# Logarithms before a group's gelu, and exponents masked before the expert search, in the attention mixers

## The chip, the cores and the metric

The kernel runs as one program on one core of a Trainium2 chip. The metric is the time of one execution on the device in microseconds; less is better. Times are medians of repeated runs of the same program. The names of the engines in the profile are: PE (TensorE, matrix multiplications), DVE (VectorE), ACT (ScalarE), POOL (GpSimd, which here issues the gathers), SP (SyncE, which here issues the loads of weights).

## The reference, cut to what matters

Two layers over 256 tokens of 1024 features, all in float32. Layer 0 mixes tokens with a short gated convolution, layer 1 with stick-breaking attention; each layer then has an expert part (PEER).

```python
# stick-breaking attention, per head, queries in blocks of 128
z = einsum('bhqd,bhkd->bhqk', q_blk, k) * scale
causal = k_pos[None, :] < q_pos[:, None]
log_not = where(causal, log_sigmoid(-z), 0.0)
after = cumsum(log_not, axis=3, reverse=True) - log_not
w = where(causal, exp(log_sigmoid(z) + after), 0.0)
out = einsum('bhqk,bhkd->bhqd', w, v)

# PEER, per chunk of 128 tokens and head (8 heads)
s1, i1 = top_k(s[:, :, 0], 16); s2, i2 = top_k(s[:, :, 1], 16)
cand = s1[..., :, None] + s2[..., None, :]        # 256 sums
top_s, top_c = top_k(cand, 16)                    # 16 experts for each token
gate = softmax(top_s)
act = gelu(einsum('chkd,cd->chk', u_tbl[idx], xc))
out = einsum('chk,chkd->cd', gate * act, v_tbl[idx])
```

Every token picks 16 experts for each of 8 heads and reads a row of 1024 numbers from each of two tables (U and V) for each: 537 MB in all, gathered from HBM.

## The kernel before, in words

Each engine has its own instruction stream, written out in order in the kernel; semaphores join them. There is no scheduler: the order is that of the Python code of each engine's block.

The experts' work is cut into 64 groups: 2 layers x 2 chunks of 128 tokens x 8 heads x 2 groups of 8 experts. The number n counts heads over the whole kernel (32), g is the group of the head. For a group:

- GpSimd gathers eight U rows for each of the 128 tokens (`gather_u`, L675), row j as soon as the dot product of the group before has left buffer j, and then eight V rows (`gather_v`, L682), each pair as soon as TensorE has used the pair before it. All gathers stand in one queue: U of a group, V of it, U of the next.
- VectorE multiplies and sums each U row with the token's vector (`dot_group`, L1820, eight instructions), waits for gelu and makes the coefficients (`coefficients`, L1835 and L1837).
- ScalarE makes gelu of the eight sums and then eight diagonal matrices from the coefficients (`weigh`, L1338 and L1346). It also makes the exponentials of the gates (`gates`, L1331).
- TensorE multiplies the diagonals with the V rows and adds to `sums` in PSUM (`combine`, L967).

In the first group of a head, VectorE then looks for the 16 experts of the next head (`find_experts`, L1765 to L1799 and L1722); GpSimd waits for its result. `step` is the first group of a head with that search, `second_group` is the other.

The attention of chunk c (c = 0, 1) is cut into pieces and laid between the 16 groups of eight heads. Each engine has a function `mixer_slot(c, t)`, called after the group of slot t. Mixer 0 (c = 0) runs beside the heads n = 8 to 15, mixer 1 beside n = 16 to 23. In mixer 1 each query block has keys of two chunks, so its tiles have twice the columns. The attention heads come in four batches j = 0 to 3. For a batch:

- TensorE makes the logits z into PSUM banks 2 and 3 (`logits`, L1011) at the end of the even slot before: t = 2, 4, 6, 8.
- ScalarE makes log(1 + exp(-|z|)) (`logs`, L1360 to L1367: Abs, Exp, Ln, after loading the table of functions that holds them).
- VectorE adds max(z, 0) and masks it (`softplus`, L1885 and L1889), t = 3, 5, 7, 9.
- TensorE adds the sums over later keys onto z (`exponents`, L1021 to L1026), same slot.
- VectorE takes min(z, 0) and masks it (`exponent`, L1895 and L1897), t = 4, 6, 8, 10.
- ScalarE makes exp of it (`weights`, L1372), TensorE multiplies with the values (`heads_out`, L1038) in the same slot.

Between these, ScalarE reads TensorE's banks of projections, queries and scores (L1274), each waiting until the bank is filled, strictly in the order in which the banks were filled. ScalarE changes between three tables of functions: one for gelu, one for the gates' exponential and the weights, one for the logarithms; each change is an ACT_TABLE_LOAD.

Of the kernel before, what the change touches and what calls it, by code (L numbers as in the profile page):

```python
# [43 lines left out]
def trunk(nc, x, norm_mix, norm_ffn, conv_w_in, conv_kernel, conv_w_out, norm_kv, w_kv,  # L44
# [354 lines left out]
    with ExitStack() as ctx:  # L399
# [857 lines left out]
        def _(act):  # L1257
# [162 lines left out]
            def heads_made(c, j):  # L1420
                read(("heads", c, j), headT[c][:, 2 * j:2 * j + 2, :], two_tiles)
# [10 lines left out]
            def mixer_slot(c, t):  # L1432

                if t == 0:
                    nc.scalar.preload_act_table_set("natural_log_exp_and_others")
                    norm_sums("kv", c)
                if t == 1:
                    key_made(c, 0)
                    qry_made(c, 0)
                    key_made(c, 0, "turned")  # L1440
                    qry_made(c, 0, "turned")
                if t == 2:
                    values_made(c, c)
                    key_made(c, 1)
                if t == 3:
                    key_made(c, 1, "turned")
                if t in (3, 5, 7, 9) and (c, t) != (1, 9):
                    if t == 5:
                        if c == 1:
                            heads_made(c, 0)  # L1450
                        keys_made(c)
                        if c == 0:
                            heads_made(c, 0)
                    logs(c, (t - 3) // 2)
                if c == 0:
                    if t == 3:
                        qry_made(c, 1)
                        qry_made(c, 1, "turned")
                    if t == 5:
                        keys_made(c, "turned")  # L1460
                        qrys_made(c)
                else:
                    if t == 3:
                        values_made(c, 0)
                        qry_made(c, 1)
                    if t == 4:
                        qry_made(c, 1, "turned")
                    if t == 5:
                        pair_queried(0, 2)
                        keys_made(c, "turned")  # L1470
                        pair_turned(0, 2)
                if t == 6 and c == 0:
                    qrys_made(c, "turned")
                if t == 7 and c == 0:
                    heads_made(c, 1)
                if t == 8 and c == 0:
                    values_made(c, 1)
                if t == 9:
                    if c == 0:
                        turned_subkeys(1, [0])  # L1480
                    else:
                        pair_queried(0, 3)
                    heads_made(c, 2)
                    if c == 1:
                        logs(c, 3)
                        pair_turned(0, 3)
                if t == 10 and c == 0:
                    turned_subkeys(1, [1, 2])
                if t in (4, 6, 8, 10):
                    weights(c, (t - 4) // 2)  # L1490
                if t == 6 and c == 1:
                    qrys_made(c)
                    heads_made(c, 1)
                    qrys_made(c, "turned")
                if t == 11:
                    if c == 0:
                        turned_subkeys(1, [3])
                    heads_made(c, 3)
                if t == 12:
                    if c == 0:  # L1500
                        gain_made(c)
                    nc.scalar.preload_act_table_set("natural_log_exp_and_others")
                    norm_sums("ffn1", c)
                    turned_norm("ffn1", c, ffnT)
                if t == 13:
                    pair_queried(c, 0)
                    pair_turned(c, 0)
                if t == 14 and c == 1:
                    gain_made(c)
                if t == 15:  # L1510
                    pair_queried(c, 1)
                    pair_turned(c, 1)
# [78 lines left out]
            for c in range(CH):  # L1591
                for t in range(SLOTS):
                    n = HEADS * (1 + c) + t // GROUPS
                    if t == 0:
                        if c == 0:
                            asked_scored(*SCORED[SLOTS - 1])
                        else:
                            pair_scored(0, 1)
                    fetch_first(c, t)
                    weigh(n, n % 2, t % GROUPS)  # L1600
                    if t % GROUPS == 0:
                        gates(n + 1, 1 - n % 2)
                    mixer_slot(c, t)
# [30 lines left out]
        def _(dve):  # L1634
# [209 lines left out]
                norm_stream(*norm)  # L1844
                dot_group(n, b, g, range(GROUP // 2, GROUP))

            def step(n, b, chunk, at, layer, look=True, scored=None, norm=None):

                opens = n % HEADS == 0
                if opens:  # L1850
                    near(chunk)
                if norm:
                    group_around(norm, n, b, 0)
                else:
                    dot_group(n, b, 0)
                if opens:
                    add_chunk(n - 1, 1 - chunk)
                coefficients(n, b, 0)
                if scored:
                    wait_read(dve, *scored)  # L1860
                if look:
                    find_experts(n + 1, at, 1 - b, layer)
# [39 lines left out]
            def mixer_slot(c, t):  # L1902

                if t == 0:
                    norm_stream("kv", c)
                if t == 1:
                    turned_norm("kv", c, [(kvT, 2 * KT), (mixT, KT)])
                if t in (3, 5, 7, 9):
                    softplus(c, (t - 3) // 2)
                if t in (4, 6, 8, 10):  # L1910
                    exponent(c, (t - 4) // 2)
                if t == 12:
                    for half in range(2):
                        wait_filled(dve, "out", c, half)
                        at = h[:, c, half * 512:(half + 1) * 512]
                        nc.vector.tensor_tensor(at, bank_of("out", c, half), at, ALU.add).then_inc(bank_read["dve"], 1)
                    norm_stream("ffn1", c)
# [83 lines left out]
            for c in range(CH):  # L2001
                chunk = 1 - c
                for t in range(SLOTS):
# [2 lines left out]
                    b = n % 2  # L2006
                    if t % GROUPS == 0:
                        if hd + 1 < HEADS:
                            step(n, b, chunk, n + 1 - NH * c, c,
                                 scored=("scoring", 0, (hd + 1) // 2) if c else ("scored0", 1, (hd + 1) // 2))  # L2010
                        else:
                            step(n, b, chunk, n + 1 - NH, 1, scored=("scoring", c, 0))
                    else:
                        second_group(n, b, chunk)
# [62 lines left out]
```

## Time and profile before

| what | value |
| --- | --- |
| time, median of 3 runs | 1666.34 us (1660.64 to 1667.68) |
| the profiled execution's own time | 1660.09 us |
| its span, first to last instruction | 1658.3 us |
| busy: PE, DVE, ACT, POOL | 62%, 62%, 23%, 59% of the span |
| read from HBM | 605.59 MB, 366 GB/s over the span |
| expert gathers on the DMA engines | 83.9% of their span |
| weights and other loads on them | 12.0% |
| granted TensorE clock | 0.816 of full speed |

A busy share says how long an engine had an instruction running; no engine is near its whole span here, and the DMA engines are. A row of the timeline reads: start and duration in us, engine, source line, operation, what is written and read, the form, how many in a row, and in brackets how long the engine was idle before it and what ended that. "remote" and "issue" mean that the profile names no instruction of this program that ended the idle time. A row of waits has the engine and line that waited, what it waited for, the total in us, how often, and the longest.

### The profile page before, as it was taken

To read this page: it belongs to the slowest core of one execution; us is meant where nothing else is said; L and a number is where in the kernel's file an instruction comes from. 1 tells how busy PE (TensorE), PEld (TensorE's weight loads), DVE (VectorE), ACT (ScalarE), POOL (GpSimd) and SP (SyncE) were. 2 spreads that over 40 slices of the span, in tenths; PEclk is the share of its full clock that TensorE was granted. 3 is DMA by queue.
4 is the path that set the end of the run, shared out by engine and by line. 5 is a ranking of instruction groups with operands and counts; after the bars stand their busy time and mean duration, and the time that the engine had idled before them with its cause. 6 is when DMAs were issued, how large, how long until landed. Compare 5 with 4: busy or idle time off the path is not lost.

```text
span 1658.3 us, 13591 instructions
## 1 busy us (share of the span) xinstructions
PE 1034.1 (62%) x4216; PEld 479.9 (29%) x4216; DVE 1028.5 (62%) x2716; ACT 387.2 (23%) x920; POOL 973.1 (59%) x1041
## 2 busy tenths in 40 slices
PE   9987676665736576637754576856667664433344
PEld 8974332221213232212211233323222221110011
DVE  3447666675767466566767555556767677477663
ACT  1111222222222133222322123232222222111112
POOL 0045566666666566666566554456566666666664
PEclk9988898888967888878787788878878877777777
DMA  9588899999999999999999899899899999999997
GB/s 332 179 315 310 331 403 410 373 388 387 383 371 363 391 403 407 390 408 403 408 403 403 325 370 376 321 356 351 326 404 409 362 374 372 381 360 370 369 378 291
DMA packets 194636, 607.57 MB, mean 366 GB/s; under 512 B 17596, under 2 KB 44292, under 8 KB 194564
## 3 DMA queue, kind: packets, MB, share of 16 engines
q0 software_dynamic: 147456, 536.94, 83.9%
q1 hardware_dynamic: 46976, 69.73, 12.0%
q8 instruction: 33, 0.54, 0.1%
q14 instruction: 39, 0.32, 0.1%
q10 hardware_dynamic: 132, 0.04, 0.0%
HBM read 605.59 MB, written 1.05 MB: 366 GB/s over the span
## 4 chain that ended last, share of the span: by engine, by line
DVE 22%; another core or an unknown queue 17%; issue 17%; PE 14%; POOL 14%; DMA 9%; ACT 6%; DVEq 0%; POOLq 0%; ACTq 0%
DVE rows L1820 10%; POOL rows L682 7%; POOL rows L675 7%; PE sums L967 6%; DMA rows<-in_peer_u,expert 5%; PE banks L783 5%; DMA rows<-in_peer_v,expert_v 5%; DVE coef L1837 2%; ACT soft_diag L1346 2%; PE sums L792 1%; ACT L1338 1%; DVE picked L1795 1%; DVE find L1791 1%; DVE find L1782 1%
## 5 line engine op out<-in xcount | busy, mean ns | idle before, releaser
L967 PE MATMUL sums<-rows,soft_diag 128*64 128x512 f32 x2048 | 570.9, 705 | 447.3 <-ACT soft_diag L1346 243.6
L682 POOL DMA_INDIRECT rows<-in_peer_v,expert_v x512 | 487.2, 952 | 432.4 <-PE sums L967 191.4
L1820 DVE SCALAR_TENSOR_TENSOR rows<-rows,xn_near 128x1024 f32<-128x1024 f32 x512 | 604.3, 1218 | 161.6 <-DMA rows<-in_peer_u,expert 99.8
L675 POOL DMA_INDIRECT rows<-in_peer_u,expert x512 | 483.2, 944 | 238.7 <-issue 147.1
L967 PEld LDWEIGHTS sums<-rows,soft_diag 128*64 128x64 f32 x2048 | 163.4, 161 | 831.7 <-issue 565.7
L1346 ACT ACTIVATE soft_diag<-stacked,coef 128x64 f32<-128x64 f32 x512 | 150.2, 340 | 280.5 <-DMA rows<-in_peer_v,expert_v 151.5
L1338 ACT ACTIVATE gelu<-dots 128x8 f32<-128x8 f32 x64 | 13.3, 208 | 394.2 <-DVE rows L1820 218.9
L1837 DVE SCALAR_TENSOR_TENSOR coef<-gelu,gate_inv,gate 64x4 f32<-64x4 f32 x256 | 56.5, 221 | 57.7 <-ACT gelu L1338 47.6
L799 PE MATMUL banks<-wring,xT 128*128 128x512 f32 x160 | 73.3, 606 | 3.4 <-issue 3.4
L1835 DVE RECIPROCAL gate_inv<-gate_sum 128x1 f32<-128x1 f32 x32 | 5.2, 163 | 107.7 <-ACT gelu L1338 63.4
L1274 ACT ACTIVATE scores<-banks 128x512 f32<-128x512 f32 (+1 forms) x48 | 24.8, 520 | 195.4 <-remote 139.3
L1885 DVE SCALAR_TENSOR_TENSOR soft_diag<-banks,soft_diag 128x512 f32<-128x512 f32 (+1 forms) x8 | 7.7, 958 | 79.1 <-ACT soft_diag L1367 56.3
L783 PE MATMUL banks<-xT,rows 128*128 128x128 f32 x448 | 51.5, 276 | 2.2 <-issue 1.4
L1338 ACT ACT_TABLE_LOAD x40 | 51.3, 1283 | 0.7
L783 PEld LDWEIGHTS banks<-xT,rows 128*128 128x128 f32 x448 | 50.6, 192 | 2.9 <-issue 1.6
L1722 DVE TENSOR_SCALAR expert_v<-expert_f 64x8 uint32<-64x8 f32 x128 | 24.7, 193 | 29.1 <-issue 27.9
L1820 DVE DVE_READ_ACCUMULATOR rows<-rows,xn_near 128x1 f32 x512 | 42.1, 82 | 0.0
L799 PEld LDWEIGHTS banks<-wring,xT 128*128 128x128 f32 x160 | 30.2, 194 | 40.6 <-issue 40.0
L1331 ACT ACT_TABLE_LOAD x31 | 39.8, 1283 | 0.5
L799 PE MATMUL banks<-wring,gain_ffnT 128*128 128x512 f32 x64 | 35.0, 700 | 2.3 <-issue 1.6
L1781 DVE MAX8 top<-find 128x8 f32<-128x256 f32 x31 | 13.3, 428 | 34.1 <-remote 32.4
L799 PE MATMUL banks<-wkept,xT 128*128 128x512 f32 x64 | 29.2, 599 | 3.4 <-issue 3.4
(230 smaller groups left out, 1002.2 us busy)
## 6 DMA issues: line engine op xcount, KB each, us to landing
wring<-in_w_kv SPq DMA_DIRECT2D x14, 1024.0 KB
rows<-in_peer_u,expert POOLq DMA_INDIRECT x512
rows<-in_peer_v,expert_v POOLq DMA_INDIRECT x512
wkept<-in_peer_w_query SPq DMA_DIRECT2D x8, 1024.0 KB
rows<-in_conv_w_in SPq DMA_DIRECT2D x7, 1024.0 KB, 12.0
wring<-in_peer_w_query SPq DMA_DIRECT2D x7, 1024.0 KB
wring<-in_attn_w_q SPq DMA_DIRECT2D x7, 1024.0 KB
wkept<-in_conv_w_out SPq DMA_DIRECT2D x4, 1024.0 KB
```

The costliest lines, as they stand in the source:

```text
L675: nc.gpsimd.indirect_dma_start(u_row[j], None, u_table, bass.IndirectOffsetOnAxis(ap=expert[n % 2][:, k:k + 1], axis=0)).then_inc(u_landed ...
L682: nc.gpsimd.indirect_dma_start(v_row[j], None, v_table, bass.IndirectOffsetOnAxis(ap=expert_v[n % 2][:, k:k + 1], axis=0)).then_inc(v_land ...
L783: last = nc.tensor.matmul(bank[:, s * tokens:(s + 1) * tokens], w[:, k, s * P:(s + 1) * P], xt[:, k, :], start=(k == 0), stop=(k == KT - 1))
L799: last = nc.tensor.matmul(bank, xt[:, kh * KT // 2 + k, :], w[:, k, :], start=(kh == 0 and k == 0), stop=(kh == 1 and k == KT // 2 - 1), s ...
L967: last = nc.tensor.matmul(sums[side * HP:(side + 1) * HP, half, :], diag[:, g * GROUP + j, :], v_row[j][:, half * 512:(half + 1) * 512], s ...
L1274: nc.scalar.activation(dst, view(banks[:, fills[n][1], :]), ACT.Copy, scale=scale).then_inc(bank_read["act"], 1)
L1331: nc.scalar.activation(gate[b][:], top[b][:], ACT.Exp, bias=negmax[:, b:b + 1], accum_out=gate_sum[:, b:b + 1]).then_inc(gate_done, 1)
L1338: nc.scalar.activation(gelu[b][:, ks], dots[b][:, ks], ACT.Gelu).then_inc(gelu_done, 1)
L1346: nc.scalar.activation(diag[:, k, :], stacked[:], ACT.Copy, scale=coef[b][:, k:k + 1]).then_inc(diag_ready, 1)
L1722: last = nc.vector.tensor_scalar(expert_v[b][to, rows], expert_f[tokens, ks], float(layer * EXPERTS), None, ALU.add)
L1820: nc.vector.scalar_tensor_tensor(out=u_row[j], in0=u_row[j], scalar=1.0, in1=xn_near[:, :, :].rearrange("p a d -> p (a d)"), op0=ALU.mult, ...
L1837: last = nc.vector.scalar_tensor_tensor(out=coef[b][to, rows], in0=gelu[b][tokens, ks], scalar=gate_inv[tokens, b:b + 1], in1=gate[b][toke ...
```

## The change

Three things move; no operation of the mathematics is added or left out.

- ScalarE: `logs(c, j)` goes out of `mixer_slot`, where it stood behind the slot's gelu and diagonals and behind some bank reads. It stands now ahead of `weigh` in slots 3, 5, 7 and 9 of both mixers.
- VectorE: `exponent(c, j)` goes out of `mixer_slot`, where it stood behind the expert search. It stands now inside `step`, behind the coefficients and ahead of the search.
- Because of the new order of functions on ScalarE, eight of its ACT_TABLE_LOADs are gone (87 before, 79 now).

```diff
@@ ScalarE, mixer_slot
-                if t in (3, 5, 7, 9) and (c, t) != (1, 9):
-                    if t == 5:
-                        if c == 1:
-                            heads_made(c, 0)
-                        keys_made(c)
-                        if c == 0:
-                            heads_made(c, 0)
-                    logs(c, (t - 3) // 2)
+                if t == 5:
+                    if c == 1:
+                        heads_made(c, 0)
+                    keys_made(c)
+                    if c == 0:
+                        heads_made(c, 0)
@@
                     heads_made(c, 2)
                     if c == 1:
-                        logs(c, 3)
                         pair_turned(0, 3)
@@ ScalarE, the loop over the slots
                     fetch_first(c, t)
+                    if t in (3, 5, 7, 9):
+                        logs(c, (t - 3) // 2)
                     weigh(n, n % 2, t % GROUPS)
@@ VectorE, step
                 coefficients(n, b, 0)
+                if attention:
+                    exponent(*attention)
                 if scored:
                     wait_read(dve, *scored)
                 if look:
@@ VectorE, mixer_slot
-                if t in (4, 6, 8, 10):
-                    exponent(c, (t - 4) // 2)
@@ VectorE, the loop over the slots
-                            step(n, b, chunk, n + 1 - NH * c, c,
+                            step(n, b, chunk, n + 1 - NH * c, c, attention=(c, (t - 4) // 2) if t in (4, 6, 8, 10) else None,
```

ScalarE in slots 3 and 4 of mixer 1, before. `soft_diag` holds both the attention's tile (forms of 1024) and the diagonals (128x64); `value`, `keyT` and `scores` are bank reads.

```order
L1274 ACTIVATE keyT<-banks 128x2x128
L1338 ACT_TABLE_LOAD
L1338 ACTIVATE gelu<-dots 128x8
L1346 ACTIVATE soft_diag<-stacked,coef 128x64 x8
L1274 ACTIVATE keyT<-banks 128x2x128
L1364 ACT_TABLE_LOAD
L1365 ACTIVATE soft_diag<-banks 128x1024
L1366 ACTIVATE soft_diag<-soft_diag 128x1024
L1367 ACTIVATE soft_diag<-soft_diag 128x1024
L1274 ACTIVATE value<-banks 128x512
L1274 ACTIVATE scores<-banks 128x256
L1338 ACT_TABLE_LOAD
```

The same place now:

```order
L1274 ACTIVATE keyT<-banks 128x2x128
L1364 ACT_TABLE_LOAD
L1365 ACTIVATE soft_diag<-banks 128x1024
L1366 ACTIVATE soft_diag<-soft_diag 128x1024
L1367 ACTIVATE soft_diag<-soft_diag 128x1024
L1338 ACT_TABLE_LOAD
L1338 ACTIVATE gelu<-dots 128x8
L1346 ACTIVATE soft_diag<-stacked,coef 128x64 x8
L1274 ACTIVATE keyT<-banks 128x2x128
L1274 ACTIVATE value<-banks 128x512
L1274 ACTIVATE scores<-banks 128x256
L1338 ACTIVATE gelu<-dots 128x8
```

The load and the three operations of the logarithms moved ahead of gelu, and the gelu of slot 4 (last row) has no load of its own any more.

VectorE in slot 4 of mixer 1, before, from the end of the expert search on (`expert`, `expert_v`) to the next group's dot products (`dots`):

```order
L1797 SCALAR_TENSOR_TENSOR expert_f<-picked 128x16
L1799 TENSOR_SCALAR expert<-expert_f 128x16
L1722 TENSOR_SCALAR expert_v<-expert_f 64x8 x4
L1895 TENSOR_SCALAR soft_diag<-banks 128x2x256
L1897 SCALAR_TENSOR_TENSOR soft_diag<-banks,hide 128x256 x2
L1820 SCALAR_TENSOR_TENSOR rows,dots<-rows,xn_near 128x1024 x8
```

The same slot now, around the start of the search (`side_v`); line numbers of the changed kernel are up to one off:

```order
L1834 RECIPROCAL gate_inv<-gate_sum 128x1
L1836 SCALAR_TENSOR_TENSOR coef<-gelu,gate_inv,gate 64x4 x4
L1896 TENSOR_SCALAR soft_diag<-banks 128x2x256
L1898 SCALAR_TENSOR_TENSOR soft_diag<-banks,hide 128x256 x2
L1764 MAX side_v<-scores 128x8 x2
```

The exponents' three instructions moved from behind the search to in front of it.

## Rows read from the trace of the kernel before

**Rows 1.** The page, part 3: DMA queue, kind, packets, MB, share

```profile
q0 software_dynamic: 147456, 536.94, 83.9%
```

**Rows 2.** Busy us and count by engine in stretches, clock, DMA share, GB/s

```profile
640.00:760.00 120.00, 69.54 (x249) 25.80 (x248) 79.53 (x221) 36.02 (x79) 74.50 (x79) 0.79 1.03 402
...
917.00:1194.00 277.00, 189.06 (x712) 90.29 (x710) 157.94 (x412) 73.46 (x154) 149.72 (x158) 0.82 0.92 343
...
1290.00:1650.00 360.00, 168.59 (x594) 51.74 (x592) 230.53 (x590) 72.59 (x186) 234.64 (x249) 0.74 0.96 368
```

**Rows 3.** Waits of the whole span: who, for whom, us, times, longest

```profile
DVE soft_diag L1885 <- ACT soft_diag L1367: 56.3, 6, 15.4
...
DVE soft_diag L1885 <- issue: 22.9, 2, 12.0
```

**Rows 4.** Waits from 915 to 1195 us, mixer 1

```profile
POOL rows L682 <- PE sums L967: 83.5, 13, 14.5
...
DVE gate_inv L1835 <- ACT gelu L1338: 52.8, 4, 17.9
...
PE banks L1021 <- DVE soft_diag L1889: 3.9, 1, 3.9
```

**Rows 5.** Timeline of ScalarE, mixer 1, slots 3 and 4

```profile
973.12 0.38 ACT L1274 ACTIVATE keyT<-banks 128x256 f32<-128x256 f32 x1 [3.06 <-remote]
973.52 1.28 ACT L1338 ACT_TABLE_LOAD   x1
974.81 0.21 ACT L1338 ACTIVATE gelu<-dots 128x8 f32<-128x8 f32 x1
...
979.60 1.02 ACT L1365 ACTIVATE soft_diag<-banks 128x1024 f32<-128x1024 f32 x1
...
981.75 1.06 ACT L1367 ACTIVATE soft_diag<-soft_diag 128x1024 f32<-128x1024 f32 x1
...
1004.86 1.28 ACT L1338 ACT_TABLE_LOAD   x1
1006.15 0.21 ACT L1338 ACTIVATE gelu<-dots 128x8 f32<-128x8 f32 x1
```

**Rows 6.** Timeline of VectorE and ScalarE, mixer 1, slot 4

```profile
1016.53 0.69 DVE L1895 TENSOR_SCALAR soft_diag<-banks 128x512 f32<-128x512 f32 x1
...
1017.91 1.21 DVE L1820 SCALAR_TENSOR_TENSOR rows<-rows,xn_near 128x1024 f32<-128x1024 f32 x1
...
1018.03 1.06 ACT L1372 ACTIVATE soft_diag<-soft_diag 128x1024 f32<-128x1024 f32 x1 [4.98 <-DVE soft_diag L1897]
```

**Rows 7.** Timeline of four engines, mixer 1, slot 7

```profile
1093.97 3.09 PE L1011 MATMUL banks<-scores,keyT 64*128 64x128 f32 x16 [12.82 <-ACT scores L1274]
...
1095.23 0.21 ACT L1338 ACTIVATE gelu<-dots 128x8 f32<-128x8 f32 x1
...
1101.37 0.94 POOL L682 DMA_INDIRECT rows<-in_peer_v,expert_v  x1 [10.94 <-PE sums L967]
...
1103.00 1.22 DVE L1885 SCALAR_TENSOR_TENSOR soft_diag<-banks,soft_diag 128x1024 f32<-128x1024 f32 x1 [6.60 <-ACT soft_diag L1367]
```

**Rows 8.** Timeline of four engines, mixer 1, slots 8 to 10

```profile
1134.25 1.77 PE L1011 MATMUL banks<-scores,keyT 64*128 64x128 f32 x16
...
1139.44 0.21 ACT L1338 ACTIVATE gelu<-dots 128x8 f32<-128x8 f32 x1 [6.77 <-issue]
...
1151.96 1.23 DVE L1885 SCALAR_TENSOR_TENSOR soft_diag<-banks,soft_diag 128x1024 f32<-128x1024 f32 x1 [11.36 <-ACT soft_diag L1367]
...
1176.72 0.94 POOL L682 DMA_INDIRECT rows<-in_peer_v,expert_v  x1 [8.89 <-PE sums L967]
```

**Rows 9.** Timeline of TensorE and ScalarE, mixer 0, slots 6 and 7

```profile
666.17 0.72 PE L1011 MATMUL banks<-scores,keyT 64*128 64x128 f32 x8
...
671.55 0.21 ACT L1338 ACTIVATE gelu<-dots 128x8 f32<-128x8 f32 x1 [7.20 <-issue]
...
679.92 1.28 ACT L1364 ACT_TABLE_LOAD   x1 [4.03 <-remote]
```

More of the change, by code:

```diff
@@ L1845, in group_around, with step @@
                 dot_group(n, b, g, range(GROUP // 2, GROUP))
-            def step(n, b, chunk, at, layer, look=True, scored=None, norm=None):
+            def step(n, b, chunk, at, layer, look=True, scored=None, norm=None, attention=None):
                 opens = n % HEADS == 0
```

## The prediction

> **What bounds the kernel now.** I read the page first, then the windows by stage, then the waits, and the timeline last. Two attention mixers run beside expert slots: mixer 0 from about 548 to 917 us and mixer 1 from 917 to 1194. A slot is one group of eight picked experts. The gathers of the experts alone take 83.9% of the DMA engines' span [rows 1]. By stage this splits. From 640 to 760 the DMA share is 1.03 at 402 GB/s: nothing that an engine does sooner can bring rows sooner there, as long as gathers keep being issued. In mixer 1 the share is 0.92 at 343 GB/s, and in the expert slots after 1290 it is 0.96 at 368 [rows 2]. So mixer 1 is the place where waits cost time, and what is lost there is not got back in the stage behind it.
>
> The wait that the change attacks is plain in the list: VectorE waits for the logarithms (L1885 for L1367) 56.3 us in 6 cases and 22.9 in 2 more, 79.2 us over eight softplus steps, nearly 10 us each [rows 3]. But a wait of VectorE is worth something only if what follows it is wanted sooner. What does mixer 1 wait for? GpSimd's gathers of V rows wait 83.5 us for TensorE's sums, 13 times, and VectorE's coefficients wait 52.8 us for gelu in 4 cases [rows 4]. The loop is: gelu, coefficients, diagonals, sums, V gathers of the next group, and behind these in GpSimd's one queue the U gathers of the group after it. VectorE's dot products are in that loop only in slots where gelu starts as the last dot product ends. In the slots where ScalarE comes late, gelu is what the loop waits for. The change puts more work ahead of just that gelu.
>
> **The logarithms, mixer 1.** One set is three operations: 979.60 to 981.75 plus 1.06, thus 3.21 us [rows 5]; in mixer 0 they have half the columns, so between half of it and all of it: I take 1.9 us, since each operation has a part that doesn't shrink. A table load is 1.28 us. Now a table load for the logarithms and their 3.21 stand behind the diagonals, and gelu in the next (even) slot needs its table back. After the change the odd slot has load, logarithms, load, gelu, and the gelu of the next even slot needs no load: eight loads fewer in all, 10.3 us of ScalarE, of which only those in slots where ScalarE is late count.
>
> Slot 3. ScalarE is late: it ends reading a bank at 973.12 + 0.38 = 973.50, and gelu begins at 974.81 though the dots were long done. After: 973.50 + 1.28 + 3.21 + 1.28 = 979.3, gelu 4.5 us later [rows 5]. VectorE gets its softplus right behind the coefficients (about 980.5 instead of 982.8) and gains 2.3, which nobody needs: the sums on TensorE are 4.5 late, and all that TensorE does behind them in order.
>
> Slot 4. gelu at 1006.15 comes behind a bank read that waits for TensorE, and behind a load (1004.86) that goes: +4.5 − 1.28 = +3.2 [rows 5]. VectorE now masks exponents in front of the search: 1016.53 to 1017.91 is 1.4 us [rows 6], nothing new in sum, but experts and gates are known 1.4 later; in return ScalarE's weights need not wait for the search. That wait was 4.98 us, to 1018.03 [rows 6]. So the weights start near 1018 again in spite of the +3.2, and TensorE, which multiplies with them next, is between 0 and +3.2 late; I take +1.0, nearer to the weights' row.
>
> Slot 5. Logits come before the dots, and logarithms and both loads (5.8) fit beneath the eight dot products (8 × 1.21 = 9.7 us [rows 6]). VectorE's wait of 12.0 us [rows 3] goes and its next dots are ahead, but the next gelu stands behind bank reads that TensorE fills, and TensorE waited for a mask of VectorE only once in mixer 1, 3.9 us [rows 4], which was not here. No gain beyond slot 6's load: +1.0 − 1.28 = −0.3.
>
> Slot 7. The new order has its worst place. The logits end at 1093.97 + 3.09 = 1097.1, and gelu ran at 1095.23, ahead of them [rows 7]. Now it runs at 1096.8 + 1.28 + 3.21 + 1.28 = 1102.6: +7.4. The V gathers that idled 10.94 us for the sums until 1101.37 idle 7.4 longer. Softplus starts behind the coefficients at about 1103.8, against 1103.00: no gain.
>
> Slots 9 and 10. I carry +6.3 on TensorE to the end of slot 8: the +7.4 less a slack of 1.1 that I allow for the start of its sums. Logits end at 1134.25 + 1.77 + 6.3 = 1142.3; gelu at 1142.3 + 5.8 = 1148.1, against 1139.44: +8.7 [rows 8]. Here the change gives something back: VectorE got its logarithms after 11.36 us of waiting, at 1151.96, and TensorE waited 3.9 us for the mask behind it [rows 4, 8]. That wait goes, so TensorE is +8.7 − 3.9 = +4.8, and slot 10's gelu loses its load, +3.5. The V gathers at 1176.72 move by the same. Mixer 1 ends 3.5 us later. From both sides: if TensorE recovers nothing between slots 7 and 9 it is +9; if logits come 5 us sooner than in this trace it is −4.
>
> A rule to weigh against this. The row shows 973.12 + 0.38 and the load at 973.52, lasting 1.28, with gelu at 974.81: no drain around a load [rows 5]. The Trainium skill ("ScalarE: Activation LUTs", What ACT_TABLE_LOAD costs) says that a switch costs 2.66 us, with a drain beside the load. By it, slots 3, 7 and 9 would each be 2.8 us worse and the sum about 5 us more. The trace does not show that, and I go by the trace.
>
> **Mixer 0.** DMA is full there, so what VectorE gets back there is worth nothing, and delays are worth nothing either while gathers are queued. One place can break through that: slot 7. Its logits stand at 666.17 + 0.72 on TensorE, but ScalarE was let through to the table load for the logarithms only at 679.92, after 4.03 us of waiting. gelu had run at 671.55 [rows 9]. In the new order gelu would run at 679.92 + 1.28 + 1.9 + 1.28 = 684.4, 12.8 us later, and so would the next V gathers. Why TensorE's signal came 13 us behind its rows the trace does not tell; in the other seven cases I see at most a few us. Bounds: 0 (signal prompt, or queue deep enough) to +12.8 (all of it idle DMA). The stage's share of 1.03 says there is a queue, so I take +3.5, nearer to nothing.
>
> **Sum.** +3.5 in mixer 1 and +3.5 in mixer 0: +7.0. The profiled execution took 1660.1 us (span 1658.3), so 1667.1 for one like it. The three timed runs have their median at 1666.3, 6.2 above the profiled one; I predict on their scale, 1673.3.
>
> **The rivals.**
> 1. The DVE wait is the bound after all (faster). In mixer 1 the waits of slots 5 and 9 (12.0 and 11.4 us [rows 3, 8]) fall to nothing, less 4 × 1.4 us for exponents ahead of the search: −17.8, 1648.5 on the scale of the runs. For it: 79.2 us is the largest single item that the change touches, and the mixer runs at 343 GB/s where 402 is possible, worth up to 277 × (1 − 343/402) = 41 us. Against it: V gathers wait for sums, not for dots. It decides from the point where TensorE is free ahead of softplus, as it was in slot 9 alone.
> 2. Everything is covered (same). gelu's delays fall into times when TensorE is behind by itself; softplus and the exponents give back what they cost. 1666.3. Also the case in which the logarithms still come late because the logits do.
> 3. Late signals are the rule (slower). When TensorE has nothing queued behind the logits, their signal comes as late as in mixer 0's slot 7. The new order makes this so, since the next sums now wait for those very logits. Then mixer 0 pays the whole 12.8 plus about 3.2 in each of slots 3 and 5, mixer 1 its 3.5: +22.7, 1689.0. For it: rows 9. Against it: one case of eight.
>
> **Chances.** My forecast 0.50 (its own range +1 to +14, half of it beyond the bound), rival 3 0.20, rival 2 0.17, rival 1 0.13. A measurement of this kernel tells about 0.5% (8.3 us) from no change. Faster 0.13; same 0.26 + 0.17 = 0.43; slower 0.24 + 0.20 = 0.44. The range goes from 1655, which leaves out most of rival 1, to 1692, which holds rival 3.
>
> **What would show it.** Right: L1885's wait is nearly gone, ScalarE has eight loads fewer, and yet in mixer 1 gelu in slots 3, 7 and 9 starts 4 to 9 us later against the dots before it, ScalarE idles for a bank ahead of the logarithms' load, GpSimd's V gathers wait longer for the sums than 83.5 us, and 917 to 1194 is a few us longer. The first mixer keeps 400 GB/s except around its slot 7. Wrong: if V gathers wait clearly less, and the second mixer is 10 us or more shorter at over 355 GB/s, the dots were in the loop where I took them out of it; if mixer 0 falls to 390 GB/s or less, signals are late more often than I assumed.

## The result: 2.1% slower

| what | before | after |
| --- | --- | --- |
| median of 10 runs each | 1665.94 us | 1699.57 us (1695.39 to 1713.81) |
| ratio after to before | | 1.0214, 95% interval 1.0176 to 1.0251 |
| span of the profiled execution | 1658.3 us | 1695.1 us |
| granted TensorE clock | 0.816 | 0.803 |
| ScalarE busy | 387.2 us | 376.5 us |
| read from HBM, mean | 366 GB/s | 358 GB/s |

The kernel after is 33.6 us slower; 1673.3 was forecast, with 1692.0 as the upper end. The windows by stage of the kernel after, cut where its mixers begin and end (busy us and count of PE, PEld, DVE, ACT, POOL, then granted clock, DMA share, GB/s), answer to [rows 2]:

```profile
640.00:760.00 120.00, 66.91 (x254) 25.09 (x252) 73.22 (x196) 27.78 (x65) 76.06 (x80) 0.80 0.96 369
...
926.40:1227.10 300.70, 193.12 (x716) 89.22 (x714) 158.15 (x411) 68.95 (x153) 149.83 (x159) 0.77 0.85 320
...
1323.00:1690.00 367.00, 172.32 (x606) 53.22 (x602) 234.68 (x599) 74.16 (x191) 237.21 (x250) 0.75 0.96 364
```

Mixer 1 took 300.7 us where it took 277, with the same work at 320 GB/s instead of 343. Mixer 0's stretch from 640 to 760 fell from 402 to 369: the DMA share is 0.96 there and was 1.03. Mixer 1 begins 9.1 us later (its slot 2's dot products at 926.4 instead of 917.3) and ends 33.3 later (slot 12's at 1227.1 instead of 1193.8). So mixer 0 is 9 us longer in this pair of executions and mixer 1 24. The 24 stand clear: from the gelu of its slot 2 to that of its slot 11, mixer 1 takes 247.6 us before, 270.7 after, 246.4 with VectorE's half of the change alone and 271.6 with ScalarE's half alone. The 9 do not by themselves: from the gelu of slot 3 of mixer 0 to that of slot 2 of mixer 1 it is 365.2 us before, 373.7 after and 365.8 with ScalarE's half alone. For mixer 0 the times of the runs below say more. Behind the mixers, to the end of the span, it is 3.5 us more.

The waits of the whole span (who and for whom, us, times, longest) of the kernel after answer to [rows 3, 4]:

```profile
POOL rows L682 <- PE sums L967: 217.6, 39, 17.9
...
DVE gate_inv L1834 <- ACT gelu L1338: 96.3, 18, 20.8
DVE coef L1836 <- ACT gelu L1338: 77.3, 12, 17.1
ACT L1364 <- remote: 76.9, 5, 22.0
```

VectorE's wait for the logarithms, 79.2 us [rows 3], is gone: softplus starts right behind the coefficients. In its place stand the rows above. VectorE waits 62.6 us more for gelu (before: 63.4 and 47.6, now 96.3 and 77.3), GpSimd's V gathers wait 26.2 more for the sums (191.4), and ScalarE's table load for the logarithms waits 76.9 us for the logits' banks, 5 times; before it was 8.1 in 2. The same places in order of time (TensorE's rows of the logits, and ScalarE's table load that waits for them; a slot's number is that of the group, and the logits of slot 4 are read in slot 5), kernel after (start, duration, engine, line, what; in brackets the idle time before it):

```profile
624.86 0.72 PE L1011 MATMUL banks<-scores,keyT 64*128 64x128 f32 x8
...
630.77 1.28 ACT L1364 ACT_TABLE_LOAD   x1 [13.98 <-remote]
...
673.06 0.72 PE L1011 MATMUL banks<-scores,keyT 64*128 64x128 f32 x8
...
681.67 1.28 ACT L1364 ACT_TABLE_LOAD   x1 [14.37 <-remote]
...
717.48 1.23 PE L1011 MATMUL banks<-scores,keyT 64*128 64x128 f32 x8
...
722.72 1.28 ACT L1364 ACT_TABLE_LOAD   x1 [10.44 <-remote]
...
1031.26 1.71 PE L1011 MATMUL banks<-scores,keyT 64*128 64x128 f32 x16
...
1043.26 1.28 ACT L1364 ACT_TABLE_LOAD   x1 [16.15 <-remote]
...
1110.96 3.09 PE L1011 MATMUL banks<-scores,keyT 64*128 64x128 f32 x16 [12.09 <-issue]
...
1114.08 1.28 ACT L1364 ACT_TABLE_LOAD   x1 [3.17 <-PE banks L1011]
...
1156.12 1.71 PE L1011 MATMUL banks<-scores,keyT 64*128 64x128 f32 x16
...
1169.91 1.28 ACT L1364 ACT_TABLE_LOAD   x1 [21.97 <-remote]
...
1175.71 0.21 ACT L1338 ACTIVATE gelu<-dots 128x8 f32<-128x8 f32 x1
...
1177.55 2.83 PE L967 MATMUL sums<-rows,soft_diag 128*64 128x512 f32 x6 [19.72 <-ACT soft_diag L1346]
...
1182.01 0.94 POOL L682 DMA_INDIRECT rows<-in_peer_v,expert_v  x1 [12.88 <-PE sums L967]
```

From the end of the logits' rows to the load are 5.2, 7.9, 4.0, 10.3, 0.03 and 12.1 us; I call this the lag of the signal. The last five rows are the loop in one piece: ScalarE idle 21.97 us, then 5.8 us of loads and logarithms, gelu, diagonals, TensorE's sums after 19.72 idle, and V gathers after 12.88.

Where gelu starts in mixer 1, from the timelines of both kernels (us; the shift has the 9.1 us taken off by which mixer 1 begins later):

| slot | 3 | 4 | 5 | 6 | 7 | 8 | 9 | 10 | 11 |
| --- | --- | --- | --- | --- | --- | --- | --- | --- | --- |
| before | 974.81 | 1006.15 | 1027.16 | 1065.65 | 1095.23 | 1114.11 | 1139.44 | 1170.73 | 1191.80 |
| after | 988.47 | 1017.90 | 1049.07 | 1081.86 | 1119.88 | 1132.19 | 1175.71 | 1203.06 | 1224.06 |
| shift | +4.6 | +2.7 | +12.8 | +7.1 | +15.6 | +9.0 | +27.2 | +23.2 | +23.2 |

Each odd slot loses 5 to 18 us and the even slot behind it gets a part back, never all.

### The profile page after: what moved, and what is told of

It is laid out like the page before. It is cut to its first block, busy times and chain, and to the rows that moved or that the text cites. A ratio compares the mean times of both kernels' runs of the same rounds, so it can differ in the third digit from the quotient of the medians.

```text
span 1695.1 us, 13583 instructions
## 1 busy us (share of the span) xinstructions
PE 1042.2 (61%) x4216; PEld 479.9 (28%) x4216; DVE 1030.9 (61%) x2716; ACT 376.5 (22%) x912; POOL 973.6 (57%) x1041
## 3 DMA queue, kind: packets, MB, share of 16 engines
HBM read 605.59 MB, written 1.05 MB: 358 GB/s over the span
## 4 chain that ended last, share of the span: by engine, by line
PE 23%; issue 20%; POOL 19%; DVE 14%; another core or an unknown queue 12%; DMA 8%; ACT 4%; POOLq 0%; DVEq 0%; ACTq 0%
POOL rows L682 11%; PE sums L967 9%; POOL rows L675 8%; DVE rows L1819 7%; PE banks L783 5%; DMA rows<-in_peer_v,expert_v 4%; DMA rows<-in_peer_u,expert 4%; PE banks L799 4%; DVE coef L1836 1%; ACT soft_diag L1346 1%; PE banks L792 1%; PE sums L792 1%; PE banks L882 0%; PE banks L775 0%
## 5 line engine op out<-in xcount | busy, mean ns | idle before, releaser
L967 PE MATMUL sums<-rows,soft_diag 128*64 128x512 f32 x2048 | 580.3, 713 | 512.4 <-ACT soft_diag L1346 303.3
L1836 DVE SCALAR_TENSOR_TENSOR coef<-gelu,gate_inv,gate 64x4 f32<-64x4 f32 x256 | 56.5, 221 | 106.7 <-ACT gelu L1338 77.3
L1338 ACT ACTIVATE gelu<-dots 128x8 f32<-128x8 f32 x64 | 13.2, 207 | 375.0 <-issue 186.0
L1834 DVE RECIPROCAL gate_inv<-gate_sum 128x1 f32<-128x1 f32 x32 | 5.2, 163 | 136.1 <-ACT gelu L1338 96.3
L792 PE MATMUL banks<-wring,xT 128*128 128x256 f32 x128 | 30.8, 394 | 2.5 <-issue 2.5
```

The lines of the kernel that those rows point to most:

```text
L792: last = nc.tensor.matmul(bank, xt[:, k, :], w[:, k, :], start=(k == 0), stop=(k == KT - 1))
L967: last = nc.tensor.matmul(sums[side * HP:(side + 1) * HP, half, :], diag[:, g * GROUP + j, :], v_row[j][:, half * 512:(half + 1) * 512], s ...
L1338: nc.scalar.activation(gelu[b][:, ks], dots[b][:, ks], ACT.Gelu).then_inc(gelu_done, 1)
L1836: last = nc.vector.scalar_tensor_tensor(out=coef[b][to, rows], in0=gelu[b][tokens, ks], scalar=gate_inv[tokens, b:b + 1], in1=gate[b][toke ...
```

## The experiments

Each ratio is to the kernel before, run on the same chip in the same series; the kernel before's own median went from 1647 to 1669 us between series, so times of different series are not compared. In parentheses stands the 95% interval.

| kernel | ratio | us |
| --- | --- | --- |
| the change | 1.0214 (1.0176 to 1.0251) | +36 |
| ScalarE's half alone | 1.0217 (1.0169 to 1.0265) | +36 |
| VectorE's half alone | 0.9992 (0.9961 to 1.0024) | -1 |
| wait alone, both mixers | 1.0115 (1.0039 to 1.0191) | +19 |
| wait alone, mixer 0 | 1.0052 (1.0012 to 1.0092) | +9 |
| wait alone, mixer 1 | 1.0035 (0.9995 to 1.0075) | +6 |
| work alone | 1.0105 (1.0065 to 1.0145) | +17 |
| one table load more, nothing else | 0.9998 (0.9958 to 1.0037) | 0 |
| wait and work | 1.0254 (1.0164 to 1.0344) | +42 |
| logarithms early in mixer 1 only | 1.0163 (1.0119 to 1.0208) | +27 |
| early in slots 3 and 7 | 1.0135 (1.0080 to 1.0190) | +22 |
| early in slots 5 and 9 | 1.0092 (1.0052 to 1.0132) | +15 |
| early in slot 9 of mixer 1 only | 0.9996 (0.9962 to 1.0029) | -1 |
| between gelu and diagonals | 1.0139 (1.0050 to 1.0227) | +23 |
| behind the diagonals at once | 0.9997 (0.9971 to 1.0024) | 0 |
| after, TensorE filled | 1.0222 (1.0154 to 1.0290) | +37 |
| after, logits twice | 1.0314 (1.0238 to 1.0390) | +52 |

(us: the ratio's excess times that series' median of before.)

**The two halves.** ScalarE's half alone leaves `exponent` behind the search; VectorE's half alone leaves `logs` in its old place.

> Only ScalarE's half of the change: logarithms ahead of gelu and diagonals, exponents behind the search as before. Theories A and B: the whole cost is here, +30 to +38 against the kernel before. Theory C: +0 to +10.

> Only VectorE's half of the change: exponents ahead of the expert search, logarithms behind the diagonals as before. Theories A and B: -5 to +3 against the kernel before, since ScalarE gets its weights up to 5 us sooner and experts come 1.4 us later. Theory C: +20 to +35.

The whole loss is in ScalarE's half. The exponents ahead of the search cost nothing and bring nothing that can be measured (0.9992, interval 0.9961 to 1.0024); the prediction's reckoning for them (1.4 us later experts, earlier weights) agrees with that.

**Wait or work.** Two stand-ins, put into the kernel before, where its logarithms stay:

```diff
                     fetch_first(c, t)
+                    if t in (3, 5, 7, 9):
+                        wait_filled(act, "z", c, (t - 3) // 2, 1)     # wait alone
+                        more_work(c)                                  # work alone
                     weigh(n, n % 2, t % GROUPS)
```

> The kernel before, with one wait more and nothing moved: in slots 3, 5, 7 and 9 of both mixers ScalarE waits for the logits' banks before it starts the group's gelu. Logarithms, tables and exponents stay where they were. Theory A (gelu now waits for a signal of TensorE that comes 10 us and more behind the logits' rows, with TensorE idle until the diagonals come): most of the +33.6 us is this wait, so +15 to +30 against the kernel before. Theory B (the logarithms and two table loads ahead of gelu, 5.8 us of ScalarE a slot, are the cost): no logarithm is ahead of gelu here, so +0 to +5. Theory C (exponents ahead of the expert search are the cost): +0 to +5.

> The kernel before, with ScalarE work added ahead of gelu in slots 3, 5, 7 and 9 of both mixers and no new wait: a table load and 6 (mixer 0) or 9 (mixer 1) small operations on a 128x128 tile of their own, absolute value, exp and ln in turn, some 2 to 3 us, and gelu's table back. Its logarithms stay where they were, so ScalarE has this work and 8 pairs of loads more than the kernel before. Theory A: the work is mostly covered or shifts only what is late already; +3 to +10. Theory B: this is the cost; +20 to +35. Theory C: +3 to +10.

> The kernel before, with both stand-ins ahead of gelu in slots 3, 5, 7 and 9 of both mixers: the wait for the logits' banks and then the added work (4.65 us in mixer 0, 5.65 us in mixer 1 by the rows of the work-only run, tables included); its own logarithms and exponents stay where they were. The wait alone gave +1.15%, the work alone +1.05%. If the loss of the change is these two and nothing else: +30 to +40 against the kernel before. If they overlap: +15 to +25. If something else of the new order (no logarithms behind the diagonals) takes part: off that range on either side.

Neither of my two theories is right alone. The wait costs 1.15%, the work 1.05%, and together they give 2.54%; their sum, 2.20%, lies in that interval, and both agree with ScalarE's half of the change, 2.17%. The added work is, by its rows, nine operations 0.34 us apart and a load on each side, 5.65 us (4.65 in mixer 0), as long as what the change puts there; this kernel has it on top of its own logarithms, though. One of the two loads is gelu's own, which stood ahead of gelu in these slots before as well (L1338 has 40 loads in the kernel before and in this one). So 8 loads are new and not the "8 pairs" of the expectation, and what is new in a slot is 4.4 us in mixer 1 and 3.4 in mixer 0. In the wait-only kernel gelu's table had been loaded under the wait, so that gelu followed at once.

> The kernel before, with ScalarE's wait for the logits' banks ahead of gelu in slots 3, 5, 7 and 9 of mixer 1 alone, nothing moved. In both mixers the same wait gave +1.15% (0.39 to 1.91). If the wait is paid in mixer 1 alone, where DMA isn't full: +12 to +20. If mixer 0 pays its part: +4 to +10. If the wait costs nothing by itself and the earlier figure was its upper edge: -3 to +3.

> The kernel before, with ScalarE's wait for the logits' banks ahead of gelu in slots 3, 5, 7 and 9 of mixer 0 alone. The same in mixer 1 gave +0.35% (-0.05 to 0.75), in both +1.15%. If the rest is mixer 0's: +0.5 to +0.9%, +8 to +15. If the full DMA of mixer 0 covers it, as the prediction had it: -3 to +5, and the figure for both mixers was at its upper edge.

Mixer 0 pays for the wait although its DMA share was 1.03: 1.0052, with the interval above 1. Mixer 1 alone gives 1.0035, under what I had expected, with an interval that holds no change; the two add up to 0.87%, inside the interval of both. The prediction let the full queue of mixer 0 swallow nearly all.

> The kernel before with nothing but a table load for the logarithms ahead of gelu in slots 3, 5, 7 and 9 of both mixers, and so gelu's own load behind it: 2.57 us of ScalarE in each, no logarithm, no wait. The larger work of the earlier experiment gave +1.05%. If ScalarE's time ahead of gelu is paid in proportion: +6 to +10 against the kernel before. If there is a slack of some us in each slot before anything is paid: -2 to +3.

Here too gelu's load had stood there before: ScalarE has 928 instructions instead of 920, so this adds 1.28 us to a slot and not 2.57. It cost nothing that can be measured, where 3.4 to 4.4 us a slot cost 17 us in all. By proportion it would have cost 17 × 10.3 / 31 = 6 us (1.003), which lies within its interval (up to 1.0037). So whether there is a slack in a slot before ScalarE's time is paid, this run does not show.

**Where.** The logarithms are early only in some slots, behind the diagonals in the others (`if early(c, t): logs(...)` ahead of `weigh`, its negation at the old place).

> The change with the logarithms moved ahead of gelu in mixer 1 alone; mixer 0 has them behind the diagonals, as before; exponents ahead of the search in both. Both costs found so far (the wait for the logits' banks, and the work with its two table loads) are per slot. Theory M1 (DMA is full in mixer 0, so a late gelu costs little there): +22 to +32 against the kernel before, nearly all of the change's loss. Theory M0 (each mixer pays the same): +14 to +20.

> Logarithms ahead of gelu in slots 3 and 7 of both mixers, behind the diagonals in slots 5 and 9. Theory S59 (the loss is made in slots 5 and 9, where the kernel after had ScalarE idle 16 and 22 us for the logits' banks in mixer 1): +4 to +12 against the kernel before. Theory S37 (my sum of the prediction, which had slot 7 as the worst place and slot 5 at nothing): +15 to +30, most of the loss.

> The complement of the run with slots 3 and 7: logarithms ahead of gelu in slots 5 and 9 of both mixers, behind the diagonals in slots 3 and 7; exponents ahead of the search. Slots 3 and 7 gave +1.35% (0.8 to 1.9), all eight give +2.1%, slot 9 of mixer 1 alone gave nothing. If slots pay each for itself, this one is what is left: +0.8%, +10 to +17. If slots 3 and 7 are where it is paid and slots 5 and 9 are covered: -3 to +6. If every delay is absorbed up to a limit for the mixer, and four of any eight slots are over it: +15 to +25.

> Logarithms ahead of gelu in slot 9 of mixer 1 alone, behind the diagonals in the seven other cases; exponents ahead of the search. Read from the profile of the kernel after, slots 9 and 10 of mixer 1 together are 14 us longer than before, of 33 in all. Theory P (that pair of slots pays for itself, since ScalarE idles 22 us there for the logits' banks): +8 to +14 against the kernel before. Theory Q (a delay in one slot is made good by the next unless the ones around it are late too): -2 to +5.

Mixer 1 has three quarters of the loss (1.63 of 2.14). By slots it divides and adds up: 1.35 for slots 3 and 7, 0.92 for 5 and 9, together 2.27. But slot 9 of mixer 1 alone costs nothing that can be measured, though the profile of that kernel shows a long wait for the banks and a late gelu, sums and V gathers. ScalarE, VectorE and GpSimd in its slots 9 and 10:

```profile
1147.84 1.28 ACT L1367 ACT_TABLE_LOAD   x1 [20.14 <-remote]
...
1153.65 0.21 ACT L1338 ACTIVATE gelu<-dots 128x8 f32<-128x8 f32 x1
...
1159.82 0.94 POOL L682 DMA_INDIRECT rows<-in_peer_v,expert_v  x1 [14.97 <-PE sums L967]
...
1175.96 0.20 ACT L1338 ACTIVATE gelu<-dots 128x8 f32<-128x8 f32 x1
```

gelu of slot 9 is 14.2 us later than before (1139.44 [rows 8]), the V gathers behind it 11.5 (before: 1148.28), but gelu of slot 10 only 5.2 (before: 1170.73), since there ScalarE was late anyhow, behind its own reads. So more than half of one slot's delay is taken up by the next. Slot 11 is still 6.1 us later, about what the interval of the time allows (up to 1.0029, 5 us), so "nothing" means less than that. In the kernel after, slots 9 and 10 arrive late already, each with its neighbours, and the same pair brings 14 us. The two profiles differ so; that the neighbours are the reason is my reading of them, as no run takes slot 9 alone out of the eight.

**Through the diagonals or through VectorE.** In the kernel after, `logs` goes between gelu and the diagonals, so that VectorE gets gelu in time.

> The kernel after, with the logarithms between gelu and the diagonals instead of ahead of gelu. VectorE gets gelu as soon as its dot products are done, so its coefficients lie beside the logarithms, and no second table load stands ahead of the diagonals (they need none of gelu's). What delays the diagonals is the wait for the banks and one load with the logarithms, 4.5 us instead of 5.8, less the 1.2 us that the coefficients take beside it. If the loss is paid through the diagonals, the sums and the V gathers: a part is left, +15 to +28 against the kernel before. If it is paid through VectorE waiting for gelu: -3 to +8.

1.39% of 2.14 stays, with an interval from 0.50 to 2.27. ScalarE's wait for the banks fell to 20.8 us in 3 cases. So a part of the loss goes through late diagonals, sums and V gathers, as the prediction's loop has it: the interval leaves out that nothing of it does. How large a part is open; VectorE's waits for gelu are 148.2 us in this kernel, 173.6 in the kernel after and 111.0 before, so the two ways are not cleanly parted.

**Was the wait that the change removes worth anything?** Here nothing is put ahead of gelu, but in slots 5 and 9 the logarithms come ahead of ScalarE's reads of banks.

```diff
-                if t in (3, 5, 7, 9) and (c, t) != (1, 9):
+                if t in (3, 5, 7, 9):
+                    logs(c, (t - 3) // 2)
                     if t == 5:
...
-                        logs(c, 3)
                         pair_turned(0, 3)
```

> Exponents ahead of the search (which alone gave 0.9992), and logarithms behind the group's diagonals as before, but there at once, ahead of ScalarE's reads of the keys' and heads' banks in slots 5 and 9. If VectorE's wait for the logarithms (79.2 us in 8 cases before) is worth anything, it is worth it here, where nothing is put ahead of gelu: -3 to -12 against the kernel before. If it is worth nothing, since VectorE is not in the loop: -2 to +3; and if the bank reads that are now later hold TensorE: +3 to +10.

0.9997. VectorE's waits for the logarithms fell only from 79.2 to 71.0 us here, so it is a weak test by itself, since the logits themselves come late. In the kernel after these waits are gone and nothing is faster for it, but other waits have grown there. So no run shows that VectorE's longest wait is worth anything, and none has removed it alone.

**Why the banks' signals come late.** Two kernels from the one after: TensorE gets multiplications by zero behind the logits, or does the logits twice.

```diff
+                    filler(t)     # t = 4, 6, 8: eight matmuls, sums += stacked x 0
...
-                    for blk in range(1 - c, 2):
+                    for blk in [*range(1 - c, 2)] * 2:
```

> The kernel after, with 8 multiplications by zero (64x512 columns, added to the sums as +0, some 0.7 us each) behind TensorE's work of slots 4, 6 and 8 of both mixers, so that TensorE has about 6 us of work behind the logits. Theory F (the signal of the logits' banks comes late because TensorE has nothing behind them): ScalarE's waits for the logits' banks at the logarithms, 76.9 us in 5 cases in the kernel after, fall below 45, and the time is 5 to 20 us under that of the kernel after, so +14 to +28 against the kernel before. Theory G (TensorE really gets there later than its rows show, whatever comes behind): the waits stay or grow, and the time is that of the kernel after or up to 10 more: +33 to +45.

> The kernel after, with each logits' multiplication issued twice (the second writes the same over the first). By the rows a bank's multiplications take 0.9 us in mixer 1, by the signals of both banks 3 to 5 and 7 to 8 us. Theory L (a fixed lag: the rows are right and only the signal comes late): ScalarE's waits for the logits' banks grow by 1 to 2 us each, and the time by +2 to +6 against the kernel after, +38 to +42 against before. Theory R (TensorE really takes as long as the signals say): the waits grow by 5 to 12 us each, and the time by +20 to +50 against the kernel after, +55 to +85 against before.

The filler did nothing for the time: 1.0222; ScalarE's waits for these banks are 85.9 us in 5 cases, not under 45. In the filled kernel, slot 8 of mixer 1, TensorE and then ScalarE:

```profile
1166.83 1.71 PE L1011 MATMUL banks<-scores,keyT 64*128 64x128 f32 x16
1168.47 7.11 PE L1019 MATMUL sums<-keep,stacked 128*64 128x512 f32 x16
...
1181.26 1.28 ACT L1371 ACT_TABLE_LOAD   x1 [21.31 <-remote]
```

The row of the logits ends at 1168.54 and ScalarE goes on 12.7 us later, with 7.1 us of work right behind the logits. So an idle TensorE behind the logits is not what makes the signal late. The condition of the prediction's rival 3 (nothing queued behind the logits) is wrong, though late signals are frequent, as it said. With the logits doubled, the same place reads:

```profile
1188.53 3.50 PE L1011 MATMUL banks<-scores,keyT 64*128 64x128 f32 x32
...
1204.72 1.28 ACT L1364 ACT_TABLE_LOAD   x1 [23.52 <-remote]
```

Twice the instructions, and from the row's end at 1192.03 to the load are 12.7 us again, where the kernel after has 12.1: at this place the lag hardly depends on how much is multiplied. But the waits for the banks grew from 76.9 to 107.4 us in 5 cases, 6 us each, more than a fixed lag explains (the time is 1.0314 against 1.0214, with intervals that overlap a little). In slot 4 of mixer 1 the lag grew from 10.3 to 12.3 us, in mixer 0 from 5.2, 7.9 and 4.0 to 12.1, 12.3 and 8.5. Neither theory of that run holds alone.

The trace also has the times at which TensorE's semaphore was raised for a filled bank, which the views do not print. In slot 8 of mixer 1 of the kernel after they are 1162.83 and 1169.89 for the two banks of logits, and ScalarE's load stands at 1169.91. So ScalarE goes on at once when it is let go, and it is TensorE's signal that is late, for both banks and not by the same time. With the logits doubled they are 1200.37 and 1204.71, nearer together, so the distance of the two is not the time of the multiplications either.

In the kernel after, the lag goes with the clock. The windows around the logits of the kernel after, in the order of its rows above (us and count of TensorE, then granted clock, DMA share, GB/s):

```profile
624.80:625.60 0.80, 0.72 (x8) 1.00 0.89 343
673.00:673.80 0.80, 0.72 (x8) 1.00 1.01 405
717.40:718.80 1.40, 1.23 (x8) 0.53 1.03 410
1031.20:1033.00 1.80, 1.71 (x16) 1.00 1.01 389
1110.90:1114.10 3.20, 3.09 (x16) 0.50 1.03 400
1156.10:1157.90 1.80, 1.71 (x16) 1.00 0.93 289
```

At the lower of the two levels (1.2 GHz) the load follows the row by 0.03 us in slot 6 of mixer 1 and by 4.0 in slot 8 of mixer 0; at the upper one by 5.2, 7.9, 10.3 and 12.1. The other kernels do not bear this out as a rule. At a granted clock of 0.50 the lag was 8.5 us in slot 8 of mixer 0 with the logits doubled, and at 1.00 it was 3.1 us in slot 4 of mixer 0 with the logarithms early in slots 5 and 9. What TensorE had done before goes with it at least as well: in slot 6 of mixer 1 it had stood idle for 12.09 us just before the logits, and there the lag is 0.02 or 0.03 us in each of seven kernels (idle 11.3 to 13.2 us). In the cases of 4.0 and 8.5 us it had run for 3.3 and 5.2 us behind a pause, and in those of 5.2, 7.9, 10.3 and 12.1 us for 9.8 to 14.6. But the kernel before has 11.4 us behind only 4.6 us of rows. No run changed TensorE's work ahead of the logits, so this stays untested. The Trainium skill ("Perfetto Trace Analysis", Tensor Engine Instruction) says that the end of a matmul in the profile is computed from its size, and that the semaphore is pushed only when PSUM has acknowledged the writes. The trace agrees as far as it goes: a row's end is no time at which another engine may surely go on. What fills the 12 us stays open.

## Why the prediction was wrong

**What held.** The loop was right: VectorE's wait is gone, the eight loads are gone (ScalarE has 912 instructions instead of 920), nothing is faster for it, and gelu, the sums and the V gathers are late in turn. Slots in which the logits' signal was no hindrance came out as worked out: slot 3 of mixer 1 +4.6 (forecast +4.5), slot 4 +2.7 (+3.2), and in slot 7, whose logits' signal was 0.03 us behind its row, gelu is 16.8 us behind the end of the last dot product instead of 8.5, thus +8.3 (+7.4; that sum began at 1096.8, though the row ends at 1097.06, which gives +7.6). The sum needed no drain around table loads.

**Slot 5, forecast at nothing (-0.3 with slot 6's load taken off), was +12.8 against the start of the mixer, and slot 6 +7.1.** The step said that the logits "come before the dots". Their row did, at 1032.97, but ScalarE could load the table only at 1043.26, after 16.15 us of waiting. I reckoned with the row's end.

**Slots 9 and 10, forecast +8.7 and +3.5, were +27.2 and +23.2.** The step took the logits' end as 1134.25 + 1.77 and hung 5.8 us on it. The kernel before already said otherwise. In its timeline of ScalarE, slot 9, behind the diagonals:

```profile
1147.44 1.28 ACT L1364 ACT_TABLE_LOAD   x1 [4.03 <-remote]
```

That is 11.4 us behind the logits' row, nearly as long as the 13.0 of mixer 0's slot 7 [rows 9]. From this row gelu would have been put at 1147.4 + 1.28 + 3.21 + 1.28 = 1153.2, +13.8 instead of +2.4 before the carry; the single-slot experiment has it at 1153.65. The give-back for the mask was real but smaller: TensorE's sums over later keys (L1021) start at 1187.21 instead of 1154.03, 24.1 us later against the start of the mixer, so 3.1 of the 27.2 us came back where 3.9 were forecast. It was small against what had been lost.

**"One case of eight" was the wrong count.** Rival 3 got 0.20 because in the other seven cases I saw "at most a few us". But a late signal is seen only where its waiter is already there. In the kernel before, ScalarE was mostly busy elsewhere when the logits' rows ended; it stood waiting for these banks at the table load twice, 8.1 us in all, and both signals were late, by 13.0 and 11.4 us. Two of two. The prediction went by the length of the wait (4.03 us), not by the time from the row's end to the waiter's start.

**Mixer 0, forecast +3.5 out of bounds of 0 to +12.8, lost about 9.** A queue of gathers does not cover it: the wait alone costs 9 us there (1.0052), the whole change 1.0214 against 1.0163 with mixer 1 alone, and 640 to 760 fell to 369 GB/s, where the prediction had named 390 or less as the sign of late signals. That sign is a coarse one: two kernels that leave the logarithms of mixer 0 where they were have 391 and 393 in that stretch. The value was chosen near nothing because the stage's share was 1.03; but V gathers wait for the sums there too, and the share had fallen to 0.96 once gelu was late.

**The carry.** I treated each slot's delay as nearly made good by the next. In one slot alone most of it was (slot 9: 0.9996), and in eight in a row it is not: of 5 to 18 us lost in an odd slot the next gives back 2 to 7. The work alone, without any wait, costs 17 us, against 7 forecast for everything. By that run this part of the miss does not hang on late signals.

So the step that failed is the time at which the logits are there, in mixer 1's slots 5 and 9 and mixer 0's 5, 7 and 9: taken as the end of TensorE's row, it was 4.0 to 12.1 us behind it, and the wait alone costs 19 us. Beside it stands the size of what is carried on, with the 17 us of the work alone.

## What to carry to other kernels

Before putting a step ahead of another on an engine, look at when its input is released to a waiting engine, not at when the producer's row ends; count late signals only over the cases in which somebody was there to wait. The long wait that the change attacked was on an engine outside the loop: removing 79 us of it brought nothing that a run shows, and what was put ahead of the engine inside the loop cost 34 us. Try such a move in one slot and in all: the slot that cost nothing measurable alone was late by more when its neighbours were late too.

## What the hardware showed

- The profile's rows of TensorE ran up to 16.1 us ahead of the release of the engine that waited for the bank (slot 8 of mixer 1 with ScalarE's half of the change alone: row's end at 1141.64, load at 1157.78), whether work stood behind (12.7 us) or not (12.1). Behind 11.3 to 13.2 us of an idle TensorE, with the granted clock at 0.50, it was 0.02 or 0.03 us in seven kernels; at 0.50 and 0.53 with other rows just ahead it was 8.5 and 4.0.
- The logits of both banks, 8 rows of 64x128 in mixer 0 and 16 in mixer 1 (two rows for each multiplication of the program), take 0.7 and 1.7 us by their rows at a granted clock of 1.00; doubling them left the lag in mixer 1's slot 8 at 12.7 us and raised it in mixer 0's slot 4 from 5.2 to 12.1.
- One table load more, 1.28 us ahead of gelu in eight slots, did not show in the time (0.9998), nor any idle time around it: it starts at 977.34, gelu's own at 978.62, gelu at 979.92.
